# Two changes of instruction order in a hybrid streaming-encoder block: high parts of the merged activations ahead of two weight splits, and the mean squares and norms of x ahead of the seventh strip's split

## The chip, the cores and the metric

The kernel runs on the eight cores of one Trainium2 chip. Each core runs the same program on its own 256 of the 2048 tokens, and no core waits for another. The metric is the device time in microseconds (us) of the slowest core. The profile shows one execution; its rows are those of core 1, the slowest in that execution, unless a group says otherwise.

Five engines have an instruction queue each, worked off in the order in which the program writes it: TensorE (PE; PEld is its weight loading), ScalarE (ACT), VectorE (DVE), GpSimd (POOL) and SyncE (SP, which here only issues DMAs). All waits between them are semaphores written by hand.

## The reference, cut to what matters

```python
h = rms_norm(x, attn_norm_g)
proj = h @ w_in                      # -> q_a | k_a | v_a | z_b | q_m
o_a = swa_sink_attention(rope(q_a), rope(k_a), v_a, sinks)     # window of 128
o_b = spatial_gating(gelu(z_b), ...)                           # blocks of 128
o_m = memory_cross_attention(q_m, *split(rms_norm(mem) @ w_mem_kv))
gates = sigmoid(h @ w_gate + b_gate)                           # three of 1024 columns
merged = gates[0] * (o_a @ wb_a) + gates[1] * (o_b @ wb_b) + gates[2] * (o_m @ wb_m)
x = x + merged @ w_out
x = x + square(relu(rms_norm(x) @ w_ff1)) @ w_ff2
return rms_norm(x)
```

All in float32, width 1024, feed-forward width 4096.

## The kernel before, in words

**Strips.** All weights are cut into 120 strips of 128 x 1024, numbered in the order in which they are used: 0 to 3 (k and three quarters of q, loaded beside x and multiplied together), 4 (`Q_S`, the last quarter of q), 5 (`V_S`), 6 and 7 (`U_S`), 8 and 9 (`Z_S`), 10 and 11 (`QM_S`), 12 to 15 (keys and values of the memory), 16 to 39 (gates), 40 to 47 (branches), 48 to 55 (`OUT0` on: w_out) and 56 to 119 (feed-forward). "The seventh strip" is strip 6.

**What a strip costs each engine.** SP loads strip s into one of four `RAW` buffers (`load`, L212); before that it waits until the subtraction of strip s-4 has freed the buffer. ACT rounds it into one of four `W_hi` buffers (`split_hi`, L684), as soon as the bytes are there and PE is done with strip s-4. DVE subtracts the rounded values from the raw ones into `W_lo` (`split_lo`, L967). PE waits for that (`w_lo`) and multiplies three times: high weights by high activations, high by low, low by high. The activations are split in the same way, high parts by ACT, low parts by DVE.

**Start.** While strip 4 is multiplied (L335), x is squared and summed; then PE sums over the partitions (`token_stat`, L306), ACT turns this into mean squares (`mean_square`, L687), POOL raises them to the power -1/2 (`power`, L1446), DVE spreads the three results into `x_rows` (`rows_of`, L972), and after strip 5 (V) PE turns `x_rows` (`spread`, L295), so that ACT can evict the norms as `x_rstd_bc` (L744). POOL's queue has, ahead of the power, four DMA issues that swap the halves of k (`swap_halves`, L1456), which wait for the eviction of k. The turning uses a unit matrix that is loaded with the positions as `EARLY` (L221).

**Middle.** The merged activations are built in two halves of 512 columns, c = 0 and 1, and for each in two token blocks t = 0 and 1. For c = 1 DVE adds the three gated terms (`sum_ready`), PE turns the sum (`turn_sum(1, t)`, L295), ACT writes the high part (`merged_high(1, t)`, L895) and DVE the low part (`merged_low(1, t)`, L1307), which lets PE start on `out_part`, the products of strips 48 to 55 with those columns. PE's order is written out by hand:

```python
out_part(0, 0); out_part(0, 1); out_part(1, 0)
turn_sum(1, 0)
out_part(1, 1)
turn_sum(1, 1)
for t in range(NT):
    out_part(2, t)          # waits for merged_low(1, t)
    out_part(3, t)
```

Beside that, SP loads not only the strips: ahead of strip 53 there is a load of 1 MB, the core's own rows of x (`x_rows_own`). ACT's order in this place is `split_hi(52)`, `merged_high(1, 0)`, `split_hi(53)`, `merged_high(1, 1)`, `split_hi(54)`; DVE's is `merged_low(1, 0)`, `split_lo(51)`, `merged_low(1, 1)`, `split_lo(52)`, `split_lo(53)`.

Of the kernel before, what the change touches and what calls it, by code (L numbers as in the profile page):

```python
# [45 lines left out]
Q_S, V_S, U_S, Z_S, QM_S = 4, 5, 6, 8, 10  # L46
# [10 lines left out]
LO_AHEAD = W_SLOTS - 1  # L57
# [25 lines left out]
def build(nc, xw, x_rows_own, gate_bias, memT, early, weights, small, gfin, yT):  # L83
    ctx = ExitStack()
    with ctx:
# [3 lines left out]
        def sem(name):  # L89
            return ctx.enter_context(nc.semaphore(name))  # L90
# [32 lines left out]
        def bank(i, n=512, o=0):  # L123
            return PS[:, 512 * i + o:512 * i + o + n]
# [39 lines left out]
        early_loaded, rest_loaded = (sem(n) for n in ("early_loaded", "rest_loaded"))  # L164
# [22 lines left out]
        def turned_sum(c, t):  # L187
            return bank(t if c == 0 else 4 + t)
# [62 lines left out]
        def _(pe):  # L251
# [42 lines left out]
            def turn(out, in_):  # L294
                return pe.transpose(out, in_, ident)  # L295

            def spread(rows, out, starts, name):

                for j, t in enumerate(starts):
                    last = turn(out[:, t:t + P], rows[:, j * P:(j + 1) * P])  # L300
                last.then_inc(name, 1)
# [37 lines left out]
            def proj(s):  # L339
                if s == Q_S:  # L340
                    strip_by_parts(s, bank(4, T), H_both, TH, HALO, T)
                    return
                if s >= V_S:
                    bank_free(s)
                at, width = (0, TH) if s == V_S else (HALO, T)
                strip(s, bank(4 if s == Q_S else s % 2, width), H_both, TH, at, width)
# [3 lines left out]
                pe.matmul(bank(7, T), warm[:, 0:P], warm, start=True, stop=True)  # L350
            first_strips()
            proj(Q_S)
            pe.wait_ge(early_loaded, 16)
            pe.wait_ge(sig["x_sum"], 4)
            pe.wait_ge(sig["power_set"], 2)
            token_stat(x_sq, bank(5), WINDOWS, sig["x_stat"])
            proj(V_S)
            pe.wait_ge(sig["x_rows_ready"], 1)
            spread(x_rows, bank(2), WINDOWS, sig["x_spread"])
            proj(U_S)  # L360
            proj(U_S + 1)
# [315 lines left out]
        def _(act):  # L677
            def split_hi(s):

                if s >= STRIPS:  # L680
                    return
                act.wait_ge(raw_loaded[s % RAW_SLOTS], 16 * (s // RAW_SLOTS))
                act.wait_ge(sig["strip_done"], s - W_SLOTS + 1)
                act.activation(W_hi[s % W_SLOTS][:], RAW[s % RAW_SLOTS][:], ACT.Copy).then_inc(sig["w_hi"], 1)  # L684

            def mean_square(src, c, n, name):
                act.activation(st[:, c:c + n], src, ACT.Copy, scale=1.0 / D, bias=EPS).then_inc(name, 1)  # L687
# [17 lines left out]
            def evict(i):  # L705

                s = FIRST - 1 if i < TOGETHER else Q_S + i - TOGETHER
                act.wait_ge(sig["strip_done"], s + 1)
                dst = q_raw[:, i - 1, :] if i else k_raw[:]
                act.activation(dst, bank(i, T if i else TH), ACT.Copy).then_inc(sig["act_evicted"], 1)  # L710
# [23 lines left out]
            split_hi(5)  # L734
            for i in range(TOGETHER):
                evict(i)
            split_hi(6)
            evict(4)
            act.wait_ge(sig["x_stat"], 1)
            mean_square(bank(5, 3), ST_MS, 3, sig["x_ms"])  # L740
            split_hi(7)
            split_hi(8)
            act.wait_ge(sig["x_spread"], 1)
# [149 lines left out]
            def merged_high(c, t):  # L893
                act.wait_ge(sig["sum_turned"], 2 * c + t + 1)
                act.activation(merged[:, 4 * c:4 * c + 4, 0, t * P:(t + 1) * P],  # L895
                               turned_sum(c, t).rearrange("p (k t) -> p k t", t=P), ACT.Copy, scale=0.5)\
                    .then_inc(sig["merged_hi"], 1)
# [10 lines left out]
            def hf_high(half, t):  # L908
                for j in range(4):
                    if j % 2 == 0:  # L910
                        act.wait_ge(sig["x1_turned"], 4 * half + 2 * t + j // 2 + 1)
                    k = 4 * half + j
                    act.activation(F[:, k, 0, t * P:(t + 1) * P], turned_x1(t, j), ACT.Copy, scale=col(C_GFFN + k))\
                        .then_inc(sig["hf_hi"], 1)

            for m in range(OUT):
                if m == 6:
                    hf_high(1, 0)
                if m == 7:
                    hf_high(1, 1)  # L920
                split_hi(OUT0 + m + W_SLOTS)
                if m < 2:
                    merged_high(1, m)
                if m == 4:
                    hf_high(0, 0)
                    hf_high(0, 1)
# [34 lines left out]
        def _(dve):  # L961
            def split_lo(s):
                if s >= STRIPS:
                    return
                dve.wait_ge(sig["w_hi"], s - HALVED + 1)
                hi, lo, raw = W_hi[s % W_SLOTS], W_lo[s % W_SLOTS], RAW[s % RAW_SLOTS][:]
                dve.tensor_tensor(lo[:], raw, f32(hi[:]), ALU.subtract).then_inc(sig["w_lo"], 1)  # L967

            def rows_of(dst, c, n, ready, name):

                dve.wait_ge(ready, 1)
                dve.tensor_copy(dst[:, 0:n * P].rearrange("p (t c) -> p t c", c=P),  # L972
                                st[:, c:c + n].unsqueeze(2).to_broadcast([P, n, P])).then_inc(name, 1)
# [43 lines left out]
            x_fold(2)  # L1017
            x_fold(3)
            split_lo(5)
            split_lo(6)  # L1020
            dve.tensor_scalar(neg_sink[:], col(C_SINK, 8), -1.0, None, ALU.mult).then_inc(sig["setup"], 1)
            def evict(s, dst, src, scale):

                dve.wait_ge(sig["strip_done"], s + 1)
                dve.tensor_tensor(dst, src, scale, ALU.mult).then_inc(sig["dve_evicted"], 1)
# [52 lines left out]
                dve.scalar_tensor_tensor(z_g[:], z_y[:], 1.0, z_raw[:], ALU.add, ALU.mult).then_inc(sig["z_ready"], 1)  # L1078

            rows_of(x_rows, ST_RSTD, 3, sig["x_rstd"], sig["x_rows_ready"])  # L1080
            for s in range(7, V_S + LO_AHEAD + 1):
                split_lo(s)
            dve.wait_ge(sig["x_rstd_ready"], 1)
            evict(V_S, v_raw[:], bank(V_S % 2, TH), x_rstd_bc[:])
# [478 lines left out]
```

## Time and profile before

| what | value |
|---|---|
| time, median of the runs shown | 390.21 us (372.93, 390.21, 410.91) |
| time of the profiled execution | 371.39 us |
| its span on the slowest core (core 1) | 369.6 us |
| spans of cores 0 to 7 | 369.1, 369.6, 366.7, 368.9, 369.3, 369.4, 366.5, 368.6 us |
| mean granted TensorE clock, cores 0 to 7 | 0.993 to 0.998 |
| busy on core 1: PE, DVE, ACT, POOL | 358.8 (97%), 261.5 (71%), 207.0 (56%), 12.1 (3%) us |

The span runs from the first to the last instruction of a core; the time of the execution has 1.8 us around it. The clock is the share of full speed that TensorE was granted. A row of the timeline has the start in us, the busy time in us, the engine, the line, the operation with its output and inputs and the number of instructions merged into the row; in brackets the time for which the engine was idle before it, and what ended that. A row for one DMA issue has its size and the time from the issue to the landing of the last byte.

### The profile page before, as it was taken

How to read it: one execution, taken by the hardware profiler on the slowest of the kernel's cores; microseconds unless marked ns; L12 is line 12 of the kernel's file. 1: busy time of each engine (PE TensorE's matmuls, PEld its weight loads, DVE VectorE, ACT ScalarE, POOL GpSimd, SP SyncE). 2: the span in 40 equal slices, each digit the busy share in tenths (PEclk: the TensorE clock that was granted, in tenths of full speed). 3: DMA queues.
4: the chain of work that ended last, by engine and by line, in shares of the span. 5: the costliest groups of instructions: out<-in, count | busy, mean ns of one | idle time of the engine just before them, and what ended most of it. 6: DMA issues, size and time to landing. Idle time of an engine off the chain costs nothing.

```text
span 369.6 us, 5183 instructions; the slowest of 8 cores (366.5 to 369.6 us)
## 1 busy us (share of the span) xinstructions
PE 358.8 (97%) x1969; PEld 307.6 (83%) x1969; DVE 261.5 (71%) x380; ACT 207.0 (56%) x344; POOL 12.1 (3%) x23
## 2 busy tenths in 40 slices
PE   8999999999999999998999999999999999999991
PEld 7999998888778888886888888888888888888881
DVE  2878779979678668987688833787438864488661
ACT  4884975687684554424566743565346553466331
POOL 0040201000200000000000000000000000000000
PEclk9999999999999999999999999999999999999997
DMA  7979997975535545596747686356754576355403
GB/s 203 302 263 252 271 282 224 279 233 171 176 109 158 166 138 174 167 272 180 252 141 207 196 236 213 125 180 214 231 170 160 183 224 223 123 183 195 134 3 114
DMA packets 19929, 71.41 MB, mean 193 GB/s; under 512 B 2304, under 2 KB 2432, under 8 KB 19648
## 3 DMA queue, kind: packets, MB, share of 16 engines
q1 hardware_dynamic: 19440, 70.12, 61.7%
q0 software_dynamic: 320, 0.69, 0.8%
q8 instruction: 16, 0.26, 0.3%
q10 hardware_dynamic: 144, 0.26, 0.2%
q14 instruction: 9, 0.07, 0.1%
HBM read 69.33 MB, written 1.05 MB: 190 GB/s over the span
## 4 chain that ended last, share of the span: by engine, by line
PE 87%; DMA 6%; issue 2%; DVE 2%; ACT 1%; SPq 1%; POOLq 0%; POOL 0%; DVEq 0%; ACTq 0%
PE PS L561 16%; PE PS L468 9%; PE PS L470 9%; PE PS L469 9%; PE PS L562 8%; PE PS L657 7%; PE PS L658 7%; PE PS L656 7%; DMA RAW<-weights 6%; PE PS L256 2%; PE PS L258 2%; PE PS L257 2%; PE PS L295 2%; PE PS L291 1%; PE PS L290 1%
## 5 line engine op out<-in xcount | busy, mean ns | idle before, releaser
L684 ACT ACTIVATE W_hi<-RAW 128x1024 fp32r<-128x1024 f32 x116 | 122.7, 1058 | 96.8 <-PE PS L658 41.2
L967 DVE TENSOR_TENSOR W_lo<-RAW,W_hi 128x1024 fp32r<-128x1024 f32 x116 | 140.9, 1220 | 42.3 <-ACT W_hi L684 42.3
L561 PE MATMUL PS<-H,W_hi 128*128 128x512 f32 x256 | 90.3, 397 | 0.0
L562 PE MATMUL PS<-H,W_lo 128*128 128x256 f32 x256 | 71.8, 281 | 0.0
L561 PEld LDWEIGHTS PS<-H,W_hi 128*128 128x128 f32 x256 | 48.1, 188 | 11.6
L562 PEld LDWEIGHTS PS<-H,W_lo 128*128 128x128 f32 x256 | 48.4, 189 | 0.2
L468 PE MATMUL PS<-W_hi,H 128*128 128x512 f32 x96 | 38.3, 399 | 0.0
L470 PE MATMUL PS<-W_hi,H 128*128 128x512 f32 x96 | 37.5, 390 | 0.0
L469 PE MATMUL PS<-W_lo,H 128*128 128x512 f32 x96 | 37.4, 390 | 0.0
L935 ACT ACTIVATE XW<-PS 128x256 f32<-128x256 f32 x32 | 12.3, 385 | 32.4 <-PE PS L562 32.2
L1384 DVE TENSOR_TENSOR XW<-PS,XW 128x256 f32<-128x256 f32 x32 | 13.6, 424 | 22.8 <-ACT XW L935 22.7
L657 PE MATMUL PS<-W_lo,M 128*128 128x512 f32 x64 | 24.9, 389 | 0.0
L657 PE MATMUL PS<-W_lo,O_hi 128*128 128x512 f32 x64 | 24.9, 389 | 0.0
L656 PE MATMUL PS<-W_hi,O_hi 128*128 128x512 f32 x64 | 24.9, 389 | 0.0
L658 PE MATMUL PS<-W_hi,M 128*128 128x512 f32 x64 | 24.9, 389 | 0.0
L656 PE MATMUL PS<-W_hi,M 128*128 128x512 f32 x64 | 24.9, 389 | 0.0
L658 PE MATMUL PS<-W_hi,O_lo 128*128 128x512 f32 x64 | 24.9, 389 | 0.0
L468 PEld LDWEIGHTS PS<-W_hi,H 128*128 128x128 f32 x96 | 18.0, 188 | 4.2 <-issue 0.6
L470 PEld LDWEIGHTS PS<-W_hi,H 128*128 128x128 f32 x96 | 18.0, 188 | 3.9
L469 PEld LDWEIGHTS PS<-W_lo,H 128*128 128x128 f32 x96 | 18.1, 188 | 3.4
L1446 POOL TENSOR_TENSOR st<-st,mh 128x1 f32<-128x1 f32 (+2 forms) x6 | 6.6, 1106 | 285.7 <-DVE st L1423 264.7
L1137 DVE SCALAR_TENSOR_TENSOR G<-PS,st,G 128x512 f32<-128x512 f32 x12 | 9.0, 751 | 7.8 <-PE PS L470 7.8
(200 smaller groups left out, 596.7 us busy)
## 6 DMA issues: line engine op xcount, KB each, us to landing
RAW<-weights SPq DMA_DIRECT2D x116, 512.0 KB, 4.4
XW<-xw SPq DMA_DIRECT2D x7, 416.0 KB, 9.1
mem_x<-memT SPq DMA_DIRECT2D x2, 512.0 KB, 9.7
G<-gate_bias SPq DMA_DIRECT2D x1, 1024.0 KB, 5.6
G<-x_rows_own SPq DMA_DIRECT2D x1, 1024.0 KB, 8.7
yT<-G SPq DMA_DIRECT2D x3, 256.0 KB, 2.9
C<-small SPq DMA_DIRECT2D x1, 640.0 KB, 8.2
XW<-XW POOLq DMA_DIRECT2D x4, 128.0 KB, 7.6
```

What stands on the lines that cost most here:

```text
L468: pe.matmul(out, hi, wh[:, cols], start=begin, stop=False)
L469: pe.matmul(out, hi, wl[:, cols], start=False, stop=False)
L470: return pe.matmul(out, lo, wh[:, cols], start=False, stop=end)
L561: pe.matmul(out, wh, src[:, k, :, :].rearrange("p v t -> p (v t)"), start=start, stop=False)
L562: return pe.matmul(out[:, 0:T], wl, src[:, k, 0, :], start=False, stop=stop)
L656: pe.matmul(acc(half, t), hi[:, tokens], wh[:, cols], start=begin, stop=False)
L657: pe.matmul(acc(half, t), hi[:, tokens], wl[:, cols], start=False, stop=False)
L658: last = pe.matmul(acc(half, t), lo[:, tokens], wh[:, cols], start=False, stop=end)
L684: act.activation(W_hi[s % W_SLOTS][:], RAW[s % RAW_SLOTS][:], ACT.Copy).then_inc(sig["w_hi"], 1)
L935: act.activation(low_side[i % 2], bank((i + 2) % 3, T, T), ACT.Copy).then_inc(sig["low_side"], 1)
L967: dve.tensor_tensor(lo[:], raw, f32(hi[:]), ALU.subtract).then_inc(sig["w_lo"], 1)
L1384: dve.tensor_tensor(summed[i % 2], bank((i + 2) % 3, T), low_side[i % 2], ALU.add).then_inc(sig["ff1_evicted"], 1)
```

## The change

It moves instructions and adds or removes none. On ACT, both `merged_high(1, t)` now stand ahead of `split_hi(52)`; before, they stood behind `split_hi(52)` and `split_hi(53)`. Also on ACT, the mean squares of x and the eviction of strip 4 (`evict(4)`) now stand ahead of `split_hi(6)`, in this order. On DVE, `split_lo(6)` moves behind `rows_of(x_rows)`, which waits for POOL's power. On PE, the wait for `EARLY` moves from `token_stat` to `spread`, where the unit matrix is first used.

```diff
@@ tensor @@
             proj(Q_S)
-            pe.wait_ge(early_loaded, 16)
             pe.wait_ge(sig["x_sum"], 4)
             pe.wait_ge(sig["power_set"], 2)
             token_stat(x_sq, bank(5), WINDOWS, sig["x_stat"])
             proj(V_S)
             pe.wait_ge(sig["x_rows_ready"], 1)
+            pe.wait_ge(early_loaded, 16)
             spread(x_rows, bank(2), WINDOWS, sig["x_spread"])
@@ scalar @@
             for i in range(TOGETHER):
                 evict(i)
-            split_hi(6)
-            evict(4)
             act.wait_ge(sig["x_stat"], 1)
             mean_square(bank(5, 3), ST_MS, 3, sig["x_ms"])
+            evict(4)
+            split_hi(6)
             split_hi(7)
@@ scalar @@
+            merged_high(1, 0)
+            merged_high(1, 1)
             for m in range(OUT):
                 if m == 6:
                     hf_high(1, 0)
                 if m == 7:
                     hf_high(1, 1)
                 split_hi(OUT0 + m + W_SLOTS)
-                if m < 2:
-                    merged_high(1, m)
@@ vector @@
             split_lo(5)
-            split_lo(6)
             dve.tensor_scalar(neg_sink[:], col(C_SINK, 8), -1.0, None, ALU.mult).then_inc(sig["setup"], 1)
@@ vector @@
             rows_of(x_rows, ST_RSTD, 3, sig["x_rstd"], sig["x_rows_ready"])
-            for s in range(7, V_S + LO_AHEAD + 1):
+            for s in range(6, V_S + LO_AHEAD + 1):
                 split_lo(s)
```

## Rows read from the trace of the kernel before

**Rows 1.** Waits of PE: engine, line, releaser; total us, times, longest.

```profile
PE PS L468 <- DVE M L1307: 1.6, 1, 1.6
```

**Rows 2.** Chain of waits, 159 to 169 us: start, us, what.

```profile
159.81 6.72 DMA RAW<-weights
166.56 1.06 ACT W_hi L684
167.62 0.49 ACT M L895
168.13 0.70 DVE M L1307
168.97 0.47 PE PS L468
```

**Rows 3.** Timeline of ACT ahead of that chain's end.

```profile
161.05 1.06 ACT L684 ACTIVATE W_hi<-RAW 128x1024 fp32r<-128x1024 f32 x1 [1.66 <-PE PS L470]
162.80 0.60 ACT L895 ACTIVATE M<-PS 128x512 fp32r<-128x512 f32 x1 [0.69 <-PE PS L295]
```

**Rows 4.** Timeline of PE around the wait.

```profile
163.99 0.60 PE L295 MATMUL PS<-EARLY,z_y 128*128 128x128 f32 x4
...
166.75 0.39 PE L469 MATMUL PS<-W_lo,M 128*128 128x512 f32 x1
166.98 0.39 PE L470 MATMUL PS<-W_hi,M 128*128 128x512 f32 x1
```

**Rows 5.** Timeline of DVE in the same stretch.

```profile
164.09 1.22 DVE L967 TENSOR_TENSOR W_lo<-RAW,W_hi 128x1024 fp32r<-128x1024 f32 x1
```

**Rows 6.** Timeline of PE on core 5, the row behind its wait.

```profile
169.13 0.47 PE L468 MATMUL PS<-W_hi,M 128*128 128x512 f32 x1 [2.10 <-DVE M L1307]
```

**Rows 7.** Timeline of PE on core 6, the row behind its wait.

```profile
166.83 0.47 PE L468 MATMUL PS<-W_hi,M 128*128 128x512 f32 x1 [0.31 <-DVE M L1307]
```

**Rows 8.** DMA issues from 162.1 to 162.6 us: size, us to landing.

```profile
RAW<-weights SPq DMA_DIRECT2D x1, 512.0 KB, 5.5
```

**Rows 9.** Timeline of ACT near the start.

```profile
23.11 1.06 ACT L684 ACTIVATE W_hi<-RAW 128x1024 fp32r<-128x1024 f32 x1 [0.93 <-DMA RAW<-weights]
...
24.34 0.16 ACT L687 ACTIVATE st<-PS 128x3 f32<-128x3 f32 x1
```

**Rows 10.** Timeline of POOL near the start.

```profile
22.00 2.22 POOL L1456 DMA_DIRECT2D k_rot<-k_raw  x4 [20.89 <-ACT XW L710]
24.59 1.59 POOL L1446 TENSOR_TENSOR st<-st,mh 128x3 f32<-128x3 f32 x1 [0.37 <-ACT st L687]
```

**Rows 11.** Timeline of DVE near the start.

```profile
24.20 1.23 DVE L967 TENSOR_TENSOR W_lo<-RAW,W_hi 128x1024 fp32r<-128x1024 f32 x1 [1.18 <-ACT W_hi L684]
...
26.21 0.56 DVE L972 COPY x_rows<-st 128x384 f32<-128x384 f32 x1 [0.70 <-POOL st L1446]
```

**Rows 12.** Timeline of core 5 near the start, DVE and POOL.

```profile
23.18 1.22 DVE L967 TENSOR_TENSOR W_lo<-RAW,W_hi 128x1024 fp32r<-128x1024 f32 x1 [0.40 <-ACT W_hi L684]
...
24.14 1.01 POOL L1446 TENSOR_TENSOR st<-st,mh 128x3 f32<-128x3 f32 x1
```

**Rows 13.** Timeline of PE near the start.

```profile
22.39 0.72 PE L306 MATMUL PS<-one,G 128*128 128x1 f32 x6
...
26.82 0.55 PE L295 MATMUL PS<-EARLY,x_rows 128*128 128x128 f32 x3
27.12 0.36 PE L256 MATMUL PS<-H,W_hi 128*128 128x256 f32 x1
```

**Rows 14.** Timeline of PE on core 7, the turning of the norms.

```profile
26.73 0.55 PE L295 MATMUL PS<-EARLY,x_rows 128*128 128x128 f32 x3 [0.48 <-DVE x_rows L972]
```

**Rows 15.** DMA issue at 6.24 us: size, us to landing.

```profile
EARLY<-early SPq DMA_DIRECT2D x1, 224.0 KB, 15.7
```

**Rows 16.** Timeline of DVE, the subtractions of strips 10 and 11.

```profile
34.16 2.35 DVE L967 TENSOR_TENSOR W_lo<-RAW,W_hi 128x1024 fp32r<-128x1024 f32 x2
```

**Rows 17.** Timeline of PE, the first product of strip 10.

```profile
39.15 0.28 PE L256 MATMUL PS<-H,W_hi 128*128 128x256 f32 x1
```

## The prediction

> **What bounds the kernel now.** I read the table first: PE is busy for 97% of the span, so only what makes PE wait, or takes work away from it, can move the end, and this change takes no work away. The next view is the waits of PE. Apart from the start of the program it has one wait of any size: 1.6 us, once, for DVE's low part of the merged activations [rows 1]. The other 97% is products back to back, at one granted clock (0.993 to 0.998 on the eight cores).
>
> The chain of waits tells what stands behind this one [rows 2]. Read it backwards from PE's product at 168.97: DVE wrote `merged_low(1, 1)` at 168.13, for which ACT had written `merged_high(1, 1)` at 167.62, and ACT was late because it stood in `split_hi(53)` at 166.56, whose bytes were issued at 159.81 and took 6.72 us to land, behind the 1 MB of `x_rows_own`. So PE waits for a strip that it doesn't need yet, through ACT's queue. What `merged_high(1, 1)` itself needs was there early: PE had turned the sum at 163.99, 0.60 long, so by 164.59 [rows 4]. ACT's timeline has the same picture a step earlier: `split_hi(52)` at 161.05, then `merged_high(1, 0)` at 162.80, released by PE's turn and not late [rows 3].
>
> The other cores have the same wait in different sizes, from 2.10 on core 5 to 0.31 on core 6 [rows 6, 7] (eight rows of this kind, one on each core). Cores 2 and 6, with the two smallest waits, have the shortest spans, 366.7 and 366.5; the rest lie at 368.6 to 369.6. The wait sets most of the difference between the cores.
>
> The start is the other place of the change. On core 1 PE turns the norms at 26.82 without a wait that the row shows, and begins strip 6 at 27.12 [rows 13]; on core 7 the turn waits 0.48 for `x_rows` [rows 14].
>
> **The change part by part.**
>
> *The merged high parts.* `merged_high(1, 0)` stays where its turn allows, at about 162.8. `merged_high(1, 1)` can follow the turn at 164.6; with 0.60 as in [rows 3] it ends at 165.2, where before it ended at 168.1. DVE has `split_lo(51)` in front of `merged_low(1, 1)`, from 164.09 to 165.31 [rows 5], so `merged_low(1, 1)` runs from 165.3 to 166.0 with the 0.70 of [rows 2]. PE reaches the product that needs it at 166.98 plus one step of 0.23, 167.21 [rows 4]: 1.2 us of slack. The wait goes as a whole. It costs PE 168.97 − 167.21 = 1.76 us now, the 1.6 of the view of waits plus the end of the last product, and this is the gain on core 1. Its bounds over the cores are 2.10 and 0.31.
>
> What is late next: `split_hi(52)` moves from 161.05 to 165.2 and ends at 166.3. `split_lo(52)` waited behind `merged_low(1, 1)` before and still does, so it runs from 166.3 to 167.5. PE wants strip 52 two blocks of six products (6 x 0.23 = 1.36 us each) behind 167.21, so at 169.9. The slack is 2.4 us. Strip 53's bytes still land at 166.5, and its subtraction ends at about 168.9, over 4 us ahead of its use. The load of strip 54 was issued at about 162.3 and landed 5.5 us later [rows 8], at 167.8, ahead of the end of the PE block (167.21 + 1.36 = 168.6) that frees its `W_hi` buffer. `RAW` of strip 52 comes free 2.4 us earlier than before, so the first strip of the feed-forward part is issued earlier too. I see nothing that takes the gain back: zero, with the slacks above as cover.
>
> *The norms.* ACT now waits for `token_stat` ahead of `split_hi(6)`. PE's sum runs from 22.39 to 23.11 [rows 13], so the mean squares (0.16) come at about 23.2 instead of 24.34, `evict(4)` follows until 23.6, and `split_hi(6)`, whose bytes were there at 23.11 [rows 9], ends at 24.7 instead of 24.17. POOL is done with its four DMA issues at 24.22 [rows 10] and that is now the later of the two, so the power begins at about 24.25 instead of 24.59.
>
> How long the power takes decides this part. The row has 1.59 us. On core 5 it took 1.01. Set beside DVE's subtraction of strip 6, the rows fall into line: on core 1 the subtraction ends at 25.43 and the power at 26.18, 0.75 later [rows 10, 11]; on core 5 at 24.40 and 25.15, again 0.75 [rows 12]. On all eight cores the difference is 0.73 to 0.75 (cores 1 and 5 shown), whenever the power began. So the power does nothing until the subtraction is over, and then needs 0.75. The change takes that subtraction away from it: `split_lo(6)` now stands behind `rows_of`, and DVE only waits. I take 0.75, so the power ends at 25.0, `x_rows` (0.56) at 25.6, and `split_lo(6)` (1.23) at 26.8, instead of 25.43. PE wants `x_rows` at 26.8, now 1.2 us early, and strip 6 at 27.12, 0.3 us after its subtraction. On core 1 this part is worth nothing; on cores with a wait at the turn up to 0.48. With 1.59 instead of 0.75, strip 6 would be ready at 27.6 and PE would wait 0.5 us: this is the lower end, −0.5, and +0.48 the upper.
>
> The Trainium skill has the reason, on its page "SBUF — State Buffer", section "SBUF: two separate sides": VectorE and GpSimd share one pair of ports as an exclusive lock, and an instruction of VectorE with two SBUF inputs blocks a GpSimd instruction that reads SBUF for its whole length. By that rule the power has no such neighbour after the change; the rows of both cores agree. Without the rule, the row alone (1.59) would give the lower end.
>
> Two smaller things move with it. SP's load of strip 10 waits for `split_lo(6)` and is issued 1.3 us later, and the loads and the memory's halves behind it in SP's queue start later by less than that, since the subtraction of strip 7 keeps its time. Strip 10 is subtracted from 34.16 on, 2.35 for it and strip 11 [rows 16], and used at 39.15 [rows 17]: 3.8 us of slack for strip 10. DVE has the same work until the eviction of V, so that doesn't move. The wait for `EARLY` is free: it was issued at 6.24 and landed 15.7 later, at 21.9 [rows 15], ahead of `token_stat` at 22.39; its new place can save 0.1 where it lands later.
>
> **The sum.** Core 1: 369.6 − 1.76 = 367.8. Core 5: 369.4 − 2.1 = 367.3. Core 6: 366.5 − 0.31 = 366.2. With the 1.8 around the span: 371.39 − 1.76 = 369.6 us, 0.5% less. A difference within 2% can't be told from no change in a measurement of this kernel. The profiled execution is 18.8 us below the median shown, 390.21, and 1.5 below the lowest. The four times at hand are 371.39, 372.93, 390.21 and 410.91; nothing that the change touches makes such differences.
>
> **The rivals.**
>
> *The power keeps its 1.59 us* (its length isn't due to DVE). For it: I have no row of three columns alone. Against it: the constant 0.75. Strip 6 is 0.5 late: 369.6 + 0.5 = 370.1. Chance 0.12.
>
> *A new wait takes the old one's place.* PE, freed at 167.2, would run into strips 52 to 54, or DVE's queue would be too full for the low parts of the next norm. For it: ACT does `split_hi(52)` 4.1 us later. Against it: slacks of 2.4 us and more, all above the 1.76 that PE gains. The gain is lost: 371.4. Chance 0.13.
>
> *Slower: the delay of the loads reaches PE.* Place: SP's queue behind `split_lo(6)`. If the power keeps 1.59, the load of strip 10 is issued 2.2 us later (27.6 instead of 25.43), and if all behind it slips as much and PE has no slack there, PE loses 2.2; on a core with the smallest gain in the middle, 0.31, the result is 371.39 − 0.31 + 2.2 = 373.3. It decides from a slip above the 3.8 us of slack of strip 10, and the row gives 1.3 to 2.2. Chance 0.05.
>
> *The reorder doesn't do what it says*, because the wait for strip 53 isn't what held `merged_high(1, 1)`. The chain names it, on every core ACT's split ahead of it ends on a DMA; 371.4 again. Chance 0.05.
>
> **How the numbers follow.** The forecast has the remaining 0.65, and its time is 369.6. Its own range is 371.39 − 2.1 − 0.48 = 368.8 to 369.6 + 1.5, the distance of the profiled execution to the lowest shown: 371.1. With the rivals the mechanisms reach to 373.3. The measured time, however, is a median of a few executions, and two of the four at hand lie near 371 to 373, one at 390, one at 411. So the range goes from 367.5 (1.3 below the forecast's own end, for cores that differ) to 392, just above 390.21: with a chance of one in four for a time beyond that, a median of three lies there in 16 of 100, and some 3 of 100 lie below. By 2%, all cases are the same time: same 0.92. Faster by over 2% needs 7.4 us, more than the waits of PE hold; 0.05 for medians that lie far apart, and 0.03 for the other side.
>
> **What would show it.** Right: no wait of PE on L468 near 167 us, `merged_high` twice in a row on ACT with the split of strip 52 behind, a power of about 0.75 us, and strip 6 starting right behind the turn. Wrong: a wait of PE on `W_lo` near 27 us (then the power was not shortened), or one between 167 and 185 us (then the gain was given back), or a later one on a strip's load near 39 to 57 us.

## The result, and the profile after

The changed kernel took 372.01 us (median of 21 runs) and the kernel before 374.54 us (21 runs, the three shown among them): a ratio of 0.9949, 95% interval 0.9925 to 0.9972. That is 0.5% less, or 1.9 us: the interval excludes no change, but the gain is inside the 2% within which two times count as the same. (Disturbed executions, such as the 390.21 and 410.91 of the table above, are in the medians of this document but in none of its ratios, so a ratio isn't the quotient of the two medians beside it.) The profiled execution took 369.83 us, with these spans:

```profile
core 0: 367.2 us, clock 0.996
core 1: 367.4 us, clock 0.997
core 2: 367.6 us, clock 0.994
core 3: 366.5 us, clock 0.994
core 4: 366.7 us, clock 0.993
core 5: 367.0 us, clock 0.998
core 6: 368.0 us, clock 0.995
core 7: 366.2 us, clock 0.995
```

Read it against the spans before. Core 1 went from 369.6 to 367.4, core 5 from 369.4 to 367.0. But cores 2 and 6, the fastest before at 366.7 and 366.5, are now the slowest, and the slowest core is the metric. So two things happened. The waits of PE on core 6 name them:

```profile
PE PS L350 <- POOL z_y L1447: 1.1, 1, 1.1
PE PS L306 <- DVE G L1009: 1.0, 1, 1.0
```

The wait at L468 [rows 1, 6, 7] is gone, here and on all eight cores. L350 is the program's start, as before. L306 is new: not the norms' `token_stat` at 22 us but its second use at 60 us, which sums the squares of the memory for the keys and values (`mem_fold`, L1009, makes them on DVE). No core waited there before; now four do, by 0.20, 0.93, 0.19 and 1.03 us on cores 1, 2, 5 and 6.

The middle of the kernel did what was meant. Core 6, ACT, DVE and PE in one timeline:

```profile
164.03 0.60 ACT L895 ACTIVATE M<-PS 128x512 fp32r<-128x512 f32 x1 [3.40 <-PE PS L295]
...
165.23 0.60 PE L295 MATMUL PS<-EARLY,z_y 128*128 128x128 f32 x4
...
165.86 0.60 ACT L895 ACTIVATE M<-PS 128x512 fp32r<-128x512 f32 x1 [1.23 <-PE PS L295]
...
166.36 1.05 ACT L684 ACTIVATE W_hi<-RAW 128x1024 fp32r<-128x1024 f32 x1
...
166.50 0.69 DVE L1306 SCALAR_TENSOR_TENSOR M<-PS,M 128x512 fp32r<-128x512 f32 x1
...
167.44 1.22 DVE L967 TENSOR_TENSOR W_lo<-RAW,W_hi 128x1024 fp32r<-128x1024 f32 x1 [0.25 <-ACT W_hi L684]
...
167.95 1.06 ACT L684 ACTIVATE W_hi<-RAW 128x1024 fp32r<-128x1024 f32 x1 [0.54 <-DMA RAW<-weights]
...
168.44 0.39 PE L468 MATMUL PS<-W_hi,M 128*128 128x512 f32 x1
```

Both `merged_high` stand together; the second follows the turn (165.83) without delay, `merged_low(1, 1)` is done at 167.19, and PE takes it up at 168.44, the same 3.2 us behind its turn as in [rows 4]. ACT still waits for strip 53 (0.54 at 167.95), but nothing that PE needs is behind it.

The start, same core, with POOL's issues and power, ACT's mean squares, DVE's rows and subtractions and PE's turn:

```profile
21.86 2.22 POOL L1455 DMA_DIRECT2D k_rot<-k_raw  x4 [20.75 <-ACT XW L710]
...
23.01 0.17 ACT L687 ACTIVATE st<-PS 128x3 f32<-128x3 f32 x1 [0.98 <-PE PS L306]
...
24.18 0.90 POOL L1445 TENSOR_TENSOR st<-st,mh 128x3 f32<-128x3 f32 x1
25.11 0.55 DVE L972 COPY x_rows<-st 128x384 f32<-128x384 f32 x1 [2.15 <-POOL st L1445]
25.58 3.49 DVE L967 TENSOR_TENSOR W_lo<-RAW,W_hi 128x1024 fp32r<-128x1024 f32 x3
...
26.61 0.49 PE L295 MATMUL PS<-EARLY,x_rows 128*128 128x128 f32 x3
26.94 0.36 PE L256 MATMUL PS<-H,W_hi 128*128 128x256 f32 x1
```

The mean squares came at 23.0 and the power behind POOL's issues at 24.18, as the steps had it. The power takes 0.90 on all eight cores, `x_rows` is done at 25.66, 0.95 ahead of its turn, and no core waits at the turn (three did before, [rows 14] is one). `split_lo(6)` is the first of the three in the row at 25.58.

Where the new wait comes from is read back from the last of these rows, on the same core:

```profile
42.78 1.06 ACT L684 ACTIVATE W_hi<-RAW 128x1024 fp32r<-128x1024 f32 x1
43.85 1.28 ACT L757 ACT_TABLE_LOAD   x1
...
47.42 1.06 ACT L684 ACTIVATE W_hi<-RAW 128x1024 fp32r<-128x1024 f32 x1 [0.74 <-DMA RAW<-weights]
48.64 1.14 ACT L724 ACTIVATE G<-mem_x 128x512 f32<-128x512 f32 x2
...
50.90 1.15 ACT L724 ACTIVATE G<-mem_x 128x512 f32<-128x512 f32 x2
...
59.70 0.41 DVE L1009 TENSOR_TENSOR G<-G 128x256 f32<-128x256 f32 x1
...
60.17 0.61 PE L306 MATMUL PS<-one,G 128*128 128x1 f32 x4 [1.03 <-DVE G L1009]
```

Strips 13 and 14 (the splits at 42.78 and 47.42) start when their bytes land; behind each ACT has work of the memory's path, and DVE's folds follow it. Before, the same row of strip 13 on core 6 was 2.7 us earlier, the last squares of the memory (L724) 3.6 us, and the last fold 3.6 us:

```profile
40.06 1.04 ACT L684 ACTIVATE W_hi<-RAW 128x1024 fp32r<-128x1024 f32 x1
41.12 1.28 ACT L757 ACT_TABLE_LOAD   x1
...
43.84 1.05 ACT L684 ACTIVATE W_hi<-RAW 128x1024 fp32r<-128x1024 f32 x1
...
47.31 1.14 ACT L724 ACTIVATE G<-mem_x 128x512 f32<-128x512 f32 x2
...
56.11 0.42 DVE L1009 TENSOR_TENSOR G<-G 128x256 f32<-128x256 f32 x1
```

And why the bytes land late begins at 24 us. The stretch from 24 to 28 us on core 6 (busy times, granted clock, DMA share, GB/s), before and then after:

```profile
24.00:28.00 4.00, 4.00 (x32) 4.00 (x32) 3.30 (x6) 2.69 (x4) 0.96 (x1) 1.00 0.79 254
```

```profile
24.00:28.00 4.00, 4.00 (x31) 3.95 (x31) 2.89 (x4) 2.74 (x4) 0.98 (x2) 1.00 0.53 180
```

The load of strip 10 waits for `split_lo(6)`, so SP has nothing to issue, and 74 GB/s less over 4 us is 0.3 MB that arrive later (on the mean of the eight cores 177 GB/s for 234). On the mean of the eight cores strip 10 is issued 1.68 us later (26.60 for 24.92); strips 11 and 12 are issued only 0.3 later and 13 and 14 at the old time, yet they land 0.81, 0.80, 1.26 and 2.34 later.

The two parts add up on each core (us; "due" is the start of L306 less its wait, "rest" goes from that start to PE's last product; the 6.6 to 7.7 us of the span behind that product are not in the table):

| | strip 6 starts | L306 due | wait there | rest | span |
|---|---|---|---|---|---|
| core 1 before | 27.12 | 59.17 | 0 | 302.69 | 369.6 |
| core 1 after | 26.50 | 58.70 | 0.20 | 301.04 | 367.4 |
| core 6 before | 26.26 | 58.30 | 0 | 301.43 | 366.5 |
| core 6 after | 26.94 | 59.14 | 1.03 | 301.04 | 368.0 |

The rest is where the merged parts act: 302.51 on the mean of the cores before, 300.95 after. The columns ahead of the wait are the start and the norms; the wait is what their reorder costs later.

### The profile page after: what moved, and what is told of

The parts are those of the page before. It is cut to its first block, busy times and chain, and to the rows that moved or that the text cites. A ratio compares the mean times of both kernels' runs of the same rounds, so it can differ in the third digit from the quotient of the medians.

```text
span 368.0 us, 5184 instructions; the slowest of 8 cores (366.2 to 368.0 us)
## 1 busy us (share of the span) xinstructions
PE 358.9 (98%) x1969; PEld 307.7 (84%) x1969; DVE 261.6 (71%) x380; ACT 206.8 (56%) x344; POOL 10.5 (3%) x23
## 3 DMA queue, kind: packets, MB, share of 16 engines
HBM read 69.33 MB, written 1.05 MB: 191 GB/s over the span
## 4 chain that ended last, share of the span: by engine, by line
PE 86%; DMA 5%; DVE 3%; issue 3%; ACT 2%; SPq 0%; POOLq 0%; POOL 0%; DVEq 0%; ACTq 0%
PE PS L561 16%; PE PS L468 10%; PE PS L470 10%; PE PS L469 10%; PE PS L562 8%; PE PS L657 7%; PE PS L656 7%; PE PS L658 7%; DMA RAW<-weights 3%; PE PS L324 3%; PE PS L295 2%; DMA XW<-xw 2%; DVE W_lo L967 1%; PE PS L335 1%; PE PS L256 1%
## 5 line engine op out<-in xcount | busy, mean ns | idle before, releaser
L468 PE MATMUL PS<-W_hi,H 128*128 128x512 f32 x96 | 38.4, 400 | 0.0
L468 PEld LDWEIGHTS PS<-W_hi,H 128*128 128x128 f32 x96 | 18.0, 188 | 4.4 <-issue 0.6
L1385 DVE SCALAR_TENSOR_TENSOR XW<-XW 128x256 f32<-128x256 f32 x32 | 13.6, 425 | 1.1
```

The costliest lines, as they stand in the source:

```text
L468: pe.matmul(out, hi, wh[:, cols], start=begin, stop=False)
L1385: dve.scalar_tensor_tensor(hid[i % 2], summed[i % 2], 0.0, summed[i % 2], ALU.max, ALU.mult)\
```

## The experiments

**The theory.** The whole gain is the merged parts'. The norms' reorder opens a hole in the issues ahead of strip 10, the memory's strips land later, and the path from them to L306 has less than that in reserve. **Rivals.** That the wait at L306 is chance of the landings; that a late issue of strip 10 has nothing to do with it; that it can be cured on DVE alone. The kernels ran in three groups, each on one chip with its own runs of the kernel before (medians 373.17, 373.78 and 374.16).

**1 and 2. One part each.** The first takes from the change only the move of `merged_high` on ACT; the second only the three edits near the start.

> Only the two high parts of the merged activations are moved. Theory (the gain is the wait of PE in the middle; the reorder of the norms opens a hole in SP's issues that reaches PE near 59 us): no wait on L468 near 167 us on any core; the power stays at 1.0 to 1.6 us; strip 10 is issued at 24.2 to 25.5, strip 13 lands at about 40.7 in the mean of the cores, and PE's wait on L306 near 59 us is absent, or under 0.3 on one core; ratio to before 0.995. Rival 1 (the wait on L306 is chance, not the change): it is there on about half the cores with up to 1 us. Rival 2 (the gain is in the norms): ratio 1.000.

> Only the norms' part of the change: mean squares and strip 4's eviction ahead of strip 6's split on ACT, strip 6's subtraction behind the rows of the norms on DVE, the wait for the unit matrix at the turn. Theory: the wait on L468 is back with 0.3 to 2.1 us; the power takes 0.90 on all cores; strip 10 is issued at 26.4 to 26.8, strip 13 lands near 41.9 in the mean, and L306 waits 0.2 to 1.0 us on about half the cores; ratio to before 1.000, at most 1.003. Rival 1: L306 waits on no core. Rival 2: ratio 0.995.

The merged parts alone: 369.54 us, ratio 0.9932 (0.9904 to 0.996); no wait on L468 or L306 on any core. The norms alone: 373.44 us, 1.0015 (0.9994 to 1.0037). Their waits of PE on core 6, the slowest at 371.1 us, hold both:

```profile
PE PS L306 <- DVE G L1009: 1.6, 1, 1.6
PE PS L350 <- POOL z_y L1447: 1.1, 1, 1.1
PE PS L468 <- DVE M L1306: 1.0, 1, 1.0
```

L306 waits on five of eight cores. So the gain is the merged parts', and the norms part has no gain of its own that shows: its interval holds no change.

**3. ACT's order and PE's wait of the change, but `split_lo(6)` ahead of `rows_of` again.** Strip 10 should be issued earlier, and the lock between DVE and POOL shows.

```diff
             split_lo(5)
+            split_lo(6)
...
-            for s in range(6, V_S + LO_AHEAD + 1):
+            for s in range(7, V_S + LO_AHEAD + 1):
```

> The change with strip 6's subtraction left on DVE where it was, ahead of the rows of the norms; ACT's and PE's part of the norms as in the change. Theory: strip 10 is issued at about 25.8, 0.4 later than before and 0.8 earlier than with the change, so the wait on L306 is gone or under 0.3; the turn of the norms doesn't wait. If GpSimd and VectorE exclude each other, the power begins first, takes 0.90, and strip 6's subtraction begins or ends with a delay of some tenths; if not, that subtraction starts within 0.1 us of its rounded values. Ratio to before 0.993 to 0.995. Rival 1: L306 waits as with the change.

370.63 us, 0.9941 (0.9915 to 0.9968). Missed: two cores wait at L306, by 1.62 and 1.04. Strip 10 was issued at 25.81 on the mean, half of the way back, and strip 13 landed at 41.96, as late as with the full change. POOL and DVE on core 4:

```profile
23.86 0.91 POOL L1446 TENSOR_TENSOR st<-st,mh 128x3 f32<-128x3 f32 x1
...
24.28 1.23 DVE L967 TENSOR_TENSOR W_lo<-RAW,W_hi 128x1024 fp32r<-128x1024 f32 x1 [1.74 <-ACT W_hi L684]
```

The subtraction begins 0.42 into the power, overlaps 0.49 of it, and neither is longer than alone. On the eight cores the two overlap by 0.04 to 0.65.

**4 and 5. The path of the memory relieved.** The first half of the memory is issued two loads earlier, ahead of strip 10, so that its bytes fill the queue while strip 10 waits; the second half keeps its place, ahead of strip 13. This is done once in the changed kernel, once with the merged parts alone.

```diff
-            for s in range(6, 12):
+            for s in range(6, 10):
                 load(s)
-            for j in range(2):
-                part = slice(j * half, (j + 1) * half)
-                sp.dma_start(mem_x[:, part], memT[:, part]).then_inc(mem_loaded[j], 16)
-                load(12 + j)
+            sp.dma_start(mem_x[:, 0:half], memT[:, 0:half]).then_inc(mem_loaded[0], 16)
+            load(10)
+            load(11)
+            load(12)
+            sp.dma_start(mem_x[:, half:2 * half], memT[:, half:2 * half]).then_inc(mem_loaded[1], 16)
+            load(13)
```

> The changed kernel with the first half of the memory's activations issued ahead of strip 10's load, where SP stands waiting for strip 6's subtraction, and the second half ahead of strip 13's. Theory (the hole in the stream of bytes is what PE pays for at L306): the hole is filled, strip 13 lands about 1 us earlier than with the change, the wait on L306 is gone; strips 10 and 11 land up to 2 us later, which their slack takes; ratio to before 0.993. Rival 1: L306 waits as often as with the change.

> The high parts moved and the memory's first half issued ahead of strip 10's load, without the reorder of the norms. Theory: no wait on L306 and none on L468; the turn of the norms waits up to 0.5 on some cores (L295), the power takes 0.9 to 1.6; ratio to before 0.992 to 0.993, no more than 0.001 from the same with the reorder (0.9922), since that is worth at most the 0.5. If the reorder of the norms has a worth of its own: 0.994 or more.

With the full change: 369.30 us, 0.9922 (0.9894 to 0.9949), no wait at L306 on any core, strip 13 landing at 39.56 on the mean although strip 10 is issued at 26.57. From 24 to 28 us the queue moves 232 GB/s on the mean of the cores, where the full change has 177. The spans lie within 0.5 us, and core 6 no longer stands out:

```profile
core 0: 366.5 us, clock 0.997
...
core 6: 366.9 us, clock 0.997
core 7: 366.9 us, clock 0.997
```

With the merged parts alone: 369.74 us, 0.9894 (0.9871 to 0.9917), no wait at L306 or L468 either (strip 13 at 39.95, ahead of the 40.74 of the merged parts alone). So the edit brings strip 13 earlier with or without the hole: it shows that the wait goes when the strip lands early, though strip 10 is issued as late as in the full change. It doesn't tell the filled hole from the 512 KB that no longer stand between strips 10 and 13.

**6. The hole alone.** The merged parts, without the norms' edits, but the load of strip 10 waits for one more subtraction.

```diff
-                    sp.wait_ge(sig["w_lo"], s - RAW_SLOTS - FIRST + 1)
+                    sp.wait_ge(sig["w_lo"], s - RAW_SLOTS - FIRST + (2 if s == 10 else 1))
```

> Only the high parts are moved (as in the first run, 0.9932), and SP issues strip 10 one subtraction later than needed, after strip 7's instead of strip 6's. ACT, DVE and PE have the order of before at the start. Theory (PE pays near 59 us for the hole in the stream of bytes, whatever makes it): strip 10 is issued at 27.0 to 27.6, strip 13 lands near 42 in the mean, L306 waits 0.2 to 1.5 us on about half the cores, ratio to before 0.995 to 0.998. Rival (the order on ACT or DVE makes the wait, not the load): L306 waits on no core, ratio 0.993.

373.84 us, 0.9992 (0.9968 to 1.0017): the whole gain of the merged parts is gone, more than was expected. The cores fall into two groups. Four issued strip 10 at 28.15 to 28.89 and landed 13 at 44.7 to 45.1: all four wait, 1.05 to 1.62. Four issued it at 26.89 to 27.16 and landed 13 at 40.3 to 40.6: none waits. SP and ACT on core 0, of the first group, then on core 1, of the second (two loads merged into the first row of each):

```profile
28.15 0.81 SPq L212 DMA_DIRECT2D RAW<-weights  x2
...
45.00 1.06 ACT L684 ACTIVATE W_hi<-RAW 128x1024 fp32r<-128x1024 f32 x1 [1.35 <-DMA RAW<-weights]
```

```profile
26.89 0.80 SPq L212 DMA_DIRECT2D RAW<-weights  x2
...
40.46 1.07 ACT L684 ACTIVATE W_hi<-RAW 128x1024 fp32r<-128x1024 f32 x1 [0.30 <-DMA RAW<-weights]
```

So a hole in the issues can make the wait without ACT's or DVE's new order. But it isn't enough by itself. Core 1's issue is later than the 26.82 of core 6 in the changed kernel, and its strip 13 lands 2.3 us earlier. What parts the groups was there ahead of the edited wait: on the four waiting cores strip 5 had landed at 21.1 to 21.3 (on the other four by 20.0) or strip 6 at 24.0 to 24.1 (by 22.3), so all that follows was issued later still. From 28 to 32 us their queues moved 36 to 104 GB/s, those of the other four 325 to 341: there the hole was made good in time. In experiment 1 core 0 had as late a strip 5 (21.1) without the longer hole, and didn't wait at L306.

**7. The cure on DVE.** The changed kernel with the last fold of the memory's squares ahead of the subtraction of strip 18, which stands in front of it.

> The changed kernel with the last fold of the memory's squares ahead of strip 18's subtraction on DVE. Theory (late bytes reach PE through ACT's squares and DVE's folds): strip 13 still lands near 42, the last fold ends 1.1 us earlier against it, the wait on L306 shrinks from up to 1.0 or 1.6 to under 0.5 and is on two cores at most; ratio to before 0.992 to 0.994. If the wait came from elsewhere: unchanged.

371.91 us, 0.9953 (0.9934 to 0.9973), no better than the full change. Missed: strip 13 landed at 44.20 on the mean, six cores still wait at L306 (0.25 to 0.70), and a new wait for a strip's low part appears on seven, as on core 6:

```profile
PE PS L468 <- DVE W_lo L967: 1.0, 1, 1.0
```

Core 6, the slowest, waited 1.6 us more for the memory's low parts. Landings so much later than in any other kernel, with an edit that acts only near 59 us, behind that landing, speak for a part of chance in them; the order on DVE wasn't cleanly tested by this run.

**8. Why ACT stood in strip 53.** The kernel before, with the 1 MB of `x_rows_own` issued behind the load of strip 53 instead of ahead of it (`s == OUT0 + 6` for `OUT0 + 5` in that place of SP's loop).

> The kernel before with the 1 MB of the core's own rows of x issued behind strip 53's load instead of ahead of it; nothing else. Theory (strip 53 is late because of the 1 MB, and holds the high part behind it on ACT): strip 53 lands 3.5 to 4.5 us after its issue instead of 6.7, the wait on L468 falls under 0.3 on most cores, ratio to before 0.994 to 0.996. Rival (strip 53 is late without it): it lands after 6 us or more, the wait stays at 0.3 to 2.1, ratio 1.000.

371.13 us, 0.993 (0.9903 to 0.9956). On core 1 the strip's load, the single issue at 160 us, lands in 4.3 us, where [rows 2] have 6.72:

```profile
RAW<-weights SPq DMA_DIRECT2D x1, 512.0 KB, 4.3
```

The wait of L468 is gone on all cores with ACT's order as it was, so the 1 MB ahead of the strip made it. The price is on the other side: the rows of x come late on three cores, core 6 first:

```profile
PE PS L295 <- DVE G L1352: 1.3, 1, 1.3
```

**9 to 11. Side by side.** The full change, the merged parts alone, and these with the earlier first half of the memory, once more on one chip.

> The changed kernel once more, on one chip with the two that follow. Theory (the norms' reorder opens a hole in the issues ahead of strip 10, and the memory path of strip 13 has at times no slack for it): ratio near 0.995, a wait of PE for the memory's squares (L306 near 59 us) on about half of the cores, 0.2 to 1.6 us, none on L468. Rival (the waits seen in the first profile were chance of the landings): as many of them as in the next kernel, and the same ratio as it within 0.002.

> The merged high parts alone, once more. Theory: ratio 0.993 as the first time, the wait at L306 on no core or one, none on L468, 0.5 to 0.9 us faster than the full change on the same chip. Rival (chance): the wait at L306 on as many cores as in the full change, and the same time.

> The merged high parts and the memory's two halves two loads earlier, once more. Theory: ratio 0.989 to 0.992, no wait on L306 and none on L468, at or up to 0.5 us below the merged high parts alone. Rival (its 0.9894 came from the chip of that call): the same ratio as the merged high parts alone within 0.002, in which case the earlier memory halves are worth nothing where strip 10 is issued early.

| kernel | us | ratio, 95% | cores waiting at L306 | strip 13 lands, mean |
|---|---|---|---|---|
| full change | 373.08 | 0.9977 (0.9957 to 0.9997) | 5 | 43.07 |
| merged parts alone | 371.44 | 0.9949 (0.992 to 0.9978) | 2 | 41.97 |
| merged parts, first memory half earlier | 370.47 | 0.9917 (0.9888 to 0.9947) | 0 | 40.20 |

The order is the theory's, but neighbours' intervals overlap; the last and the first are apart. The rival has a share: the merged parts alone waited on two cores this time, up to 1.62 us, and on none in experiment 1; experiment 8, without any of the norms' edits, had 1.61 on one.

All cores of the profiles with DVE's folds as they were (12 profiles, 96 cores), sorted by the landing of strip 13, show how the wait hangs on that landing. Landed at 42.9 us or later: 18 cores, and all 18 wait at L306. Between 42.3 and 42.8: six of ten. Earlier: one of 68, by 0.20. Of the profiles with the memory's first half at the old place, the three with all of the norms' edits land strip 13 at 42.48 on the mean, and 14 of 24 cores wait; the four without an edit ahead of strip 10 (before, the merged parts twice, experiment 8) land it at 41.33, and 5 of 32 wait. The difference of 1.15 us leads into the place where the wait begins. It rests on a few executions, whose means nearly meet (41.93 to 43.07 against 40.67 to 41.97), and in time the cost of the reorder isn't clear of the noise: on one chip 0.9977 with it and 0.9949 without, with intervals that overlap.

## Why the prediction was right or wrong

*The merged parts: right.* The wait went as a whole, on every core, and in experiment 1 with nothing else changed. The steps held to a tenth or two: `merged_low(1, 1)` was done 1.25 us ahead of PE (1.2 was said), strip 52 and 53 in time, and no wait between 167 and 185 us. From L306 to the end core 1 needs 1.65 us less; 1.76 was said.

*The power: mechanism right, size off.* Without DVE's subtraction it lost its long cases, but it takes 0.90 where the sum took 0.75, the distance between the two ends in [rows 10 to 12]. That distance isn't the power's length: some of the power runs while the subtraction still does, or the end of the subtraction isn't where it is let go. The Trainium skill, "SBUF — State Buffer", section "SBUF: two separate sides", says that whichever of the two starts first keeps the shared ports for its whole instruction and the other blocks. Experiment 3 shows the other order, the power first by 0.42 us: by that rule the subtraction would have ended near 26.0, and it ended at 25.51, its 1.23 unchanged. The measurement decides: the rule held here with DVE first, roughly, and not with POOL first. With 0.90, `x_rows` is still in time and the rival that the power keeps 1.59 falls; it cost nothing in the first profile. In the second profile of the full change, core 6 had POOL's four issues at 22.89, the power at 25.20 and a wait of 0.56 for strip 6 at 27.97, the case that "would make it wrong": on one core of 16.

*The step that failed* is "the loads and the memory's halves behind it in SP's queue start later by less than that ... 3.8 us of slack for strip 10". The issue times came much as said (1.7 later for strip 10, where 1.3 was said, and 0.3 for 11 and 12). Wrong was to ask only what strip 10 can stand, and so the sum has no term for the loads behind it. The loads behind it don't start much later but land later, since 0.3 MB are missing from the queue, and the first to miss them isn't PE's product but ACT in the middle of the memory's path to L306. Strip 13 landed at 40.67 on the mean before and at 41.79 on the latest core, and the wait begins between 42.3 and 42.9: 1.6 to 2.2 us of reserve on the mean, 0.5 to 1.1 on that core. The slower rival had the place right, SP's queue behind `split_lo(6)`, but put the point from which it decides at 3.8 us of slip; 1.7 us in the issue of strip 10, 1.3 in the landing of strip 13, were enough on half of the cores.

*The sum.* Core by core it said 367.8, 367.3 and 366.2 for cores 1, 5 and 6, and 367.4, 367.0 and 368.0 came: it holds where PE doesn't wait at L306 for long, and fails on core 6, where the wait alone is 1.03. 1.76 was forecast and 1.9 measured, but that is luck and doesn't make the sum right: on the profiled cores the merged parts took 1.56 off on the mean, the slowest core then paid 1.03 at L306, and cores differ in their start by up to 0.9. The profiled times (371.39 and 369.83) each go by the slowest of eight cores: before one with a long wait at L468, after the one with the longest at L306. The rival of a new wait in place of the old was sought behind L468, where there is none. The level was set wrong as well: 371.39 is below all of the 21 times of the kernel before (372.06 and up), so 369.6 came out 2.4 under the 372.01 measured, while 0.5% off the median of 374.54 would have come to 372.7.

*Open.* Why the landings of the same kernel differ by over a microsecond between executions (41.97 and 40.74 for the merged parts alone), and why core 6 lost more than the hole explains (3.1 us against some 1.1: 0.3 MB at the 273 and 286 GB/s of the stretches from 32 to 40 us). Whether the cores delay one another's loads, no run here separates.

## What to carry over

When a step is moved and a queue's load slips with it, follow every load behind it to its first reader, whichever engine that is, and take the smallest slack of the queue, not that of the load that slips. Here 0.3 MB that were missing from the queue near 26 us came out as landings 0.8 to 2.3 us later for the next loads; where the queue made them good at once, as on four cores of experiment 6, the landings kept their time. A low-priority operand in an in-order queue ahead of a ready one is worth moving, and here that was the whole gain. The version to keep is the merged parts with the memory's first half issued two loads earlier: 0.9894 and 0.9917 on two chips. With the norms' edits on top it is about as good (0.9922 on a third), so they cost nothing that shows where the queue is kept full, and nothing here shows that they gain.

## What the runs showed that was not expected

A wait of PE can cost twice. In the second profile of the full change core 2 waited 1.74 us at L306; then (stretches with PE, PEld, DVE, ACT and POOL busy, granted clock, DMA share, GB/s) the clock fell to its lower level:

```profile
61.00:62.00 1.00, 1.00 (x5) 0.98 (x6) 1.00 (x2) 0.17 (x1) 0.06 (x1) 0.57 0.06 25
62.00:63.00 1.00, 1.00 (x4) 0.73 (x3) 1.00 (x1) 0.00 (x0) 1.00 (x1) 0.50 0.00 0
...
64.00:65.00 1.00, 1.00 (x4) 0.79 (x4) 1.00 (x2) 0.49 (x1) 0.00 (x0) 0.72 0.97 254
65.00:66.00 1.00, 1.00 (x7) 0.80 (x6) 0.86 (x2) 0.57 (x1) 0.00 (x0) 1.00 0.95 393
```

A granted clock of 0.50 is 1.2 GHz. PE worked on without a gap, its products 0.63 us long for 0.39, and its way from L306 to the end took 302.56 instead of the 300.83 to 301.11 of cores without this: 1.5 to 1.7 us on top of the wait. Eight cores of all profiles waited 1.6 us or more at L306; on six the clock fell so, on two it stayed at 1.00 (the merged parts alone in the last group, and experiment 8). It stayed at 1.00 too behind the waits of 1.6 to 2.1 at L468 before. What decides is open; but it makes a rare wait on one core of eight a matter of 3 us for the metric.
